# v's projection as seven half-size products per column group, interleaved last row pairs, and an earlier code projection

## What was changed

1. v is computed in seven products of half the contraction depth (four matmuls each) per group of 128 token columns, in place of eight such halves. The sums of hT's blocks (`T1`, `T2`, `VT3`, `VT4`) and of the weights (three in `s56` and `w1`, one in `VS3`) are made by VectorE. Products 1, 6, 7 and 4 accumulate in one bank, and 5 and 3 in another; ScalarE copies the bank to SBUF after 1, 5 and 6, and VectorE adds those copies to the bank after 2, 7 and 3.
2. `fill_a` puts v's 14 pairs of products first and ten of r's groups after them; `fill_b` has two empty places. The short matmuls of the chain take banks 4 to 7 only.
3. In the first feed-forward layer, and in the last tile's second, the down projection's row pairs 2 and 3 are interleaved, both with the plan that had been row pair 3's: five products of each, then the two last of each. The squares of row pairs 2 and 3 are summed chunk by chunk, and the first chunk's norm sum is placed after row pair 2's sixth product.
4. The code projection stands ahead of k's second chunk, whose evictions move from VectorE to ScalarE.

```diff
-DOWN_BANKS = [(6, 7, 2, 3, 5), (0, 1, 4, 5, 7)]
+DOWN_BANKS = [(6, 7, 2, 3, 6), (0, 1, 4, 5, 7)]
...
-    if i < 3:
-        return STEADY
-    return SUMS_EARLY if layer == 1 and t + 1 < NT else FIRST_CHUNK_EARLY
+    if layer == 1 and t + 1 < NT:
+        return SUMS_EARLY if i == 3 else STEADY
+    return FIRST_CHUNK_EARLY if i >= 2 else STEADY
+
+
+def down_steps(t, layer):
+
+    steps = [(i, pos) for i in range(4) for pos in range(7)]
+    if down_plan(t, layer, 3) is FIRST_CHUNK_EARLY:
+        steps[14:] = [(i, pos) for part in (range(5), range(5, 7)) for i in (2, 3) for pos in part]
+    return steps
...
+V_ORDER = (1, 5, 6, 2, 7, 3, 4)
+
+
 def fill_a():
-    first = [("v", blk, nh) for blk in range(4) for nh in range(2)]
-    rest = [("v", blk, nh) for blk in range(4, 8) for nh in range(2)]
-    return first + [("r", m, 0) for m in range(8)] + rest
+    products = [(u, n) for u in range(4) for n in V_ORDER]
+    return [("v",) + tuple(products[i:i + 2]) for i in range(0, 28, 2)] + [("r", m, 0) for m in range(8)] + [
+        ("r", m, 1) for m in range(2)]
 
 
 def fill_b():
-    return [("r", m, 1) for m in range(8)] + [("gate", m, s) for m in range(8) for s in range(2)]
-
-
-def v_signal(blk, nh):
-    return "v_act" if (blk + nh) % 2 == 0 else "v_dve"
+    items = [("r", m, 1) for m in range(2, 8)] + [("gate", m, s) for m in range(8) for s in range(2)]
+    return items[:8] + [None] + items[8:17] + [None] + items[17:]
...
+    VT3 = [over(f"VT3{i}", xbuf[1 - i], 16, [128, 4, SUB], F16) for i in range(2)]
+    VT4 = [over(f"VT4{i}", xbuf[1 - i], 20, [128, 4, SUB], F16) for i in range(2)]
+    VS3 = [over(f"VS3{i}", xbuf[1 - i], 24, [128, 4, SUB], F16) for i in range(2)]
+    vcp = [{n: over(f"vcp{n}{i}", xbuf[1 - i], home, [128, SUB], F32) for n, home in ((1, 28), (5, 30), (6, 6))}
+           for i in range(2)]
...
-                load(("v", t, nh), win_d[2 + nh], ("v", t, 7, nh))
+                load(("v", t, nh), win_d[2 + nh], ("v", t, 3, (2, 4)[nh]))
+            a0, b0, a1, e, b1 = order
+            last_reader[a0] = ("v", t, 3, 6)
+            order[:] = [b0, a1, a0, e, b1]
+            turn[0] = 0
...
-            for i in range(4):
-                for n, bank, fresh, _ in down_plan(t, l, i):
+            for i, pos in down_steps(t, l):
+                for n, bank, fresh, _ in down_plan(t, l, i)[pos:pos + 1]:
...
-                    if i == 3 and n == 5 and down_plan(t, l, 3) is FIRST_CHUNK_EARLY:
+                    if i == 2 and n == 5 and down_plan(t, l, 3) is FIRST_CHUNK_EARLY:
                         ones("mix" if l == 0 else "fin", t, 0, NORM_BANK)
...
+                if s == 1:
+                    code(t)
                 for m in range(4):
-                    proj(("k", t, m, s), ("k", t, m, s), wk_, m, 8, hT, s)
-            wc = v3(weights("code", t), 8, 32)
-            for s in range(2):
-                b = ring()
-                group(("code", t, s), b, ("code", t, s),
-                      [(banks[b][32 * (kc % 4):32 * (kc % 4) + 32, :], wc[:, kc, :], hT[:, kc, sl(s)], kc < 4, kc >= 4)
-                       for kc in range(8)], adds=True)
+                    proj(("k", t, m, s), ("k" if s == 0 else "k_act", t, m, s), wk_, m, 8, hT, s)
+
+            small_turn = [0]
+
+            def other():
+
+                small_turn[0] += 1
+                return 4 + (small_turn[0] - 1) % 4
+
+            def v_product(u, n):
+                w0, w1 = (v3(slots_h[SLOT.get(("v", t, nh), 0)], 8, 512) for nh in range(2))
+                s56 = v3(slots_h[SLOT.get(("q", t), 0)], 8, 512)
+                side, w = {1: (hT[:, 0:4, sl(0)], w0[:, 0:4]), 5: (T1, s56[:, 0:4]), 6: (T2, s56[:, 4:8]),
+                           2: (hT[:, 4:8, sl(0)], w0[:, 4:8]), 7: (VT3[t % 2], w1[:, 0:4]),
+                           3: (hT[:, 4:8, sl(1)], VS3[t % 2]), 4: (VT4[t % 2], w1[:, 4:8])}[n]
+                if u == 0:
+                    if n == 1:
+                        weights("v", t, 0)
+                    elif n == 4:
+                        weights("v", t, 1)
+                        pe.wait_ge(S["vt"], at("vt", t, 4))
+                    elif n in (5, 6, 7, 3):
+                        pe.wait_ge(S["vw"], at("vw", t, n))
+                        if n != 3:
+                            pe.wait_ge(S["vt"], at("vt", t, {5: 1, 6: 2, 7: 3}[n]))
+                b = {1: u % 2, 6: u % 2, 7: u % 2, 4: u % 2, 5: 2 + u % 2, 3: 2 + u % 2}[n] if n != 2 else other()
+                reader = {1: ("v_cp", t, u, 1), 5: ("v_cp", t, u, 5), 6: ("v_cp", t, u, 6), 2: ("v_dve", t, u, 2),
+                          7: ("v_dve", t, u, 7), 3: ("v_dve", t, u, 3), 4: ("v_act", t, u)}[n]
+                fresh = n in (1, 5, 2)
+                group(("v", t, u, n), b, reader,
+                      [(banks[b], side[:, kc, u * 128:(u + 1) * 128], w[:, kc, :], fresh and kc == 0, kc == 3) for kc in range(4)],
+                      adds=not fresh)
...
-                b = ring()
+                b = other()
...
-                pe.wait_ge(S["v_act"], at("v_act", t, c, c % 2))
-                pe.wait_ge(S["v_dve"], at("v_dve", t, c, 1 - c % 2))
+                if c == 0:
+                    pe.wait_ge(S["v_act"], at("v_act", t, 3))
+                    pe.wait_ge(S["v_dve"], at("v_dve", t, 3, 3))
...
+            places = [(i, c) for i in range(4) for c in range(2)]
+            if down_plan(t, l, 3) is FIRST_CHUNK_EARLY:
+                places[4:] = [(2, 0), (3, 0), (2, 1), (3, 1)]
+            for i, c in places:
...
+                if s == 1:
+                    for m in range(4):
+                        key = ("k", t, m, s)
+                        act.wait_ge(S["mm"], at("mm", *key))
+                        act.activation(out=kT[:, m, sl(s)], in_=banks[BANK.get(key, 0)], func=AF.Copy).then_inc(
+                            S["k_act"], tick("k_act", t, m, s))
+
+            def v_product(u, n):
+                key = ("v", t, u, n)
+                if n in (1, 5, 6):
+                    act.wait_ge(S["mm"], at("mm", *key))
+                    if u > 0:
+                        act.wait_ge(S["v_dve"], at("v_dve", t, u - 1, {1: 2, 5: 7, 6: 3}[n]))
+                    act.activation(out=vcp[t % 2][n][:], in_=banks[BANK.get(key, 0)], func=AF.Copy).then_inc(
+                        S["v_cp"], tick("v_cp", t, u, n))
+                elif n == 4:
+                    act.wait_ge(S["mm"], at("mm", *key))
+                    act.activation(out=vT[:, u, 512:1024], in_=banks[BANK.get(key, 0)], func=AF.Copy).then_inc(
+                        S["v_act"], tick("v_act", t, u))
...
+        def chunk_summed(kind, t, c):
+            dve.wait_ge(S["sq"], at("sq", kind, t, c, 2))
+            dve.tensor_tensor(out=sqraw[:, c, 0, :], in0=sqraw[:, c, 0, :], in1=sqraw[:, c, 1, :], op=ALU.add).then_inc(
+                S["half"], tick("half", kind, t, 2, c))
+            dve.wait_ge(S["half"], at("half", kind, t, 2, c))
+            dve.tensor_tensor(out=sqacc[:, c], in0=sqacc[:, c], in1=sqraw[:, c, 0, :], op=ALU.add).then_inc(
+                S["sqsum"], tick("sqsum", kind, t, 2, c))
...
+            scaled("mix", t, 1)
+            for m in range(4):
+                key = ("k", t, m, 0)
+                dve.wait_ge(S["mm"], at("mm", *key))
+                dve.tensor_copy(out=kT[:, m, sl(0)], in_=banks[BANK.get(key, 0)]).then_inc(S["k"], tick("k", t, m, 0))
+            b11, b12, b21, b22 = hT[:, 0:4, sl(0)], hT[:, 0:4, sl(1)], hT[:, 4:8, sl(0)], hT[:, 4:8, sl(1)]
+            for c in range(2):
+                dve.wait_ge(S["h"], at("h", "mix", t, c, 7))
+            dve.tensor_tensor(out=T1[:], in0=b12, in1=b11, op=ALU.subtract).then_inc(S["vt"], tick("vt", t, 1))
+            dve.wait_ge(S["vt"], at("vt", t, 1))
+            dve.tensor_tensor(out=T2[:], in0=b22, in1=T1[:], op=ALU.subtract).then_inc(S["vt"], tick("vt", t, 2))
+            dve.tensor_tensor(out=VT3[t % 2][:], in0=b22, in1=b12, op=ALU.subtract).then_inc(S["vt"], tick("vt", t, 3))
+            dve.wait_ge(S["vt"], at("vt", t, 2))
+            dve.tensor_tensor(out=VT4[t % 2][:], in0=b21, in1=T2[:], op=ALU.subtract).then_inc(S["vt"], tick("vt", t, 4))
             for s in range(2):
                 key = ("code", t, s)
                 dve.wait_ge(S["mm"], at("mm", *key))
                 dve.tensor_scalar(out=aT[:, sl(s)], in0=banks[BANK.get(key, 0)], scalar1=small[:, O_ROW:O_ROW + 1],
                                   scalar2=None, op0=ALU.add).then_inc(S["code"], tick("code", t, s))
+            w0, w1 = (v3(slots_h[SLOT.get(("v", t, nh), 0)], 8, 512) for nh in range(2))
+            s56 = v3(slots_h[SLOT.get(("q", t), 0)], 8, 512)
+            for nh in range(2):
+                i = SLOT.get(("v", t, nh), 0)
+                dve.wait_ge(S[f"slot{i}"], at(f"slot{i}", "v", t, nh))
+            dve.wait_ge(S["mm"], at("mm", "q", t, 3, 1))
```

(67 more changed lines are left out.)

## The program it belongs to

```python
x = x + 0.5 * swiglu(rmsnorm(x), ffn1_w1, ffn1_w3, ffn1_w2)
h = rmsnorm(x)
q, k, v, r, a_code, u, ga, gb = split_cols(h @ w_in, IN_SIZES)   # 512,512,1024,1024,16,512,1024,1024
log_a = log_sigmoid(a_code @ w_alpha + b_alpha) / 16
o = gla_chunked(q * 128**-0.5, k, v, log_a)    # 4 heads, S_t = diag(a_t) S_{t-1} + k_t^T v_t, o_t = q_t S_t
y_a = (rmsnorm(o) * silu(r)) @ w_up_a
y_b = pooling_mixer(u) @ w_up_b
x = x + (sigmoid(ga) * y_a + sigmoid(gb) * y_b) @ w_mix_out
x = x + cross_attention(rmsnorm(x), rmsnorm(mem))
x = x + 0.5 * swiglu(rmsnorm(x), ffn2_w1, ffn2_w3, ffn2_w2)
out = rmsnorm(x)
```

## Baseline

| What | before |
|---|---|
| time, median of 3 | 3016.4 us |
| the profiled execution | 3018.44 us, span 3016.9 us on its slowest core (the eight: 2989.3 to 3016.9 us) |
| TensorE (PE) busy | 2959.5 us, 98%, 14630 matmuls |
| VectorE (DVE) busy | 1906.8 us, 63% |
| ScalarE (ACT) busy | 1132.7 us, 38% |
| chain that ended last | PE 94%, DVE 3%, DMA 2%, issue 1% |
| decay chain's stretch, 2524 to 2570 us | PE 46.00, DVE 24.80, ACT 24.95 of 46.00 us |
| the chunked attention behind it, 2570 to 2625 us | PE 55.00, DVE 40.99, ACT 35.32 of 55.00 us |
| a VectorE subtraction of 128x2048 f16 | 1.2 us |
| the end | last update ends near 2999.7, scalings of the first chunk 2999.58 to 3004.96, of the second 3004.88 to 3010.26 us |

### Its profile

The page is one execution under the profiler, slowest core; times in us unless marked ns, Lnnn a source line. Parts: engine busy times, 40 slices in busy tenths (PEclk is TensorE's granted clock), DMA queues, the critical chain, the costliest instruction groups (busy, mean ns, idle before and its releaser), DMA issues.

```text
span 3016.9 us, 44757 instructions; the slowest of 8 cores (2989.3 to 3016.9 us)
## 1 busy us (share of the span) xinstructions
PE 2959.5 (98%) x14630; PEld 1384.3 (46%) x14630; DVE 1906.8 (63%) x2705; ACT 1132.7 (38%) x1608; POOL 184.6 (6%) x299
## 2 busy tenths in 40 slices
PE   7999999999999999999999999999999999999997
PEld 3544454444444455444444445444444444544443
DVE  3126477667687447667758646766757754676674
ACT  3121353454134145245324235435423414524431
POOL 1000000100000000010000000010000000001000
PEclk8889999999999999999999999999999999999999
DMA  9579542524874544424445453343445453522343
GB/s 182 93 140 210 110 80 47 150 46 83 203 158 120 120 68 80 120 57 74 131 121 117 149 99 71 57 126 56 84 149 124 115 134 60 95 70 57 69 115 119
DMA packets 47561, 321.19 MB, mean 106 GB/s; under 512 B 5808, under 2 KB 6512, under 8 KB 12144
## 3 DMA queue, kind: packets, MB, share of 16 engines
q0 software_dynamic: 37696, 258.23, 42.7%
q1 hardware_dynamic: 9648, 60.10, 5.5%
HBM read 452.79 MB, written 42.21 MB: 164 GB/s over the span
## 4 chain that ended last, share of the span: by engine, by line
PE 94%; DVE 3%; DMA 2%; issue 1%; ACT 0%; DVEq 0%; SPq 0%; ACTq 0%; POOLq 0%
PE psum_all L662 92%; DMA sb_sloth<-ffn_w 1%; PE psum_all L717 1%; PE psum_all L675 1%; DVE sb_hT L1437 0%; DVE sb_xbuf L1440 0%; DMA sb_xbuf<-x 0%; DVE sb_hT L1440 0%; DVE ov_ga_hi L1878 0%; DVE ov_pwA L1846 0%; DVE ov_pwB L1851 0%; DVE ov_dfT L1855 0%; DVE ov_t L1874 0%; DVE ov_nmx L1896 0%; DVE sb_xbuf L1608 0%
## 5 line engine op out<-in xcount | busy, mean ns | idle before, releaser
L662 PE MATMUL psum_all<-sb_hT,sb_sloth 128*128 128x512 f16 x6368 | 1442.5, 384 | 12.5 <-DMA sb_sloth<-ffn_w 12.2
L662 PEld LDWEIGHTS psum_all<-sb_hT,sb_sloth 128*128 128x128 f16 x6368 | 621.9, 99 | 765.4 <-issue 94.3
L662 PE MATMUL psum_all<-ov_T,sb_sloth 128*128 128x512 f16 x1512 | 346.9, 379 | 0.2
L662 PE MATMUL psum_all<-ov_gated,sb_sloth 128*128 128x512 f16 x1408 | 315.1, 379 | 0.0
L1608 DVE SCALAR_TENSOR_TENSOR sb_xbuf<-psum_all,sb_xbuf 128x512 f32<-128x512 f32 x237 | 161.8, 689 | 236.8 <-PE psum_all L662 236.3
L1123 ACT ACTIVATE ov_sqraw<-sb_xbuf 128x1024 bf16<-128x1024 f32 x64 | 65.0, 1051 | 469.4 <-DVE sb_xbuf L1608 469.4
L1511 DVE TENSOR_TENSOR ov_scratch<-psum_all,ov_scratch 128x1024 f32<-128x1024 f32 x126 | 153.6, 1224 | 121.4 <-PE psum_all L662 120.9
L662 PEld LDWEIGHTS psum_all<-ov_T,sb_sloth 128*128 128x128 f16 x1512 | 147.5, 98 | 179.6 <-issue 16.0
L1445 DVE TENSOR_TENSOR ov_gated<-psum_all,ov_sl 128x512 f16<-128x512 f32 x163 | 111.3, 687 | 177.3 <-PE psum_all L662 143.3
L662 PEld LDWEIGHTS psum_all<-ov_gated,sb_sloth 128*128 128x128 f16 x1408 | 137.8, 98 | 166.1
L1111 ACT ACTIVATE ov_sq<-sb_xbuf 128x2048 bf16<-128x2048 f32 x42 | 79.9, 1909 | 319.5 <-DVE sb_xbuf L1887 243.7
(11 more groups left out here) (204 smaller groups left out, 3237.4 us busy)
## 6 DMA issues: line engine op xcount, KB each, us to landing
sb_sloth<-ffn_w POOLq DMA_DIRECT2D x88, 1024.0 KB, 8.7
sb_sloth<-w_in POOLq DMA_DIRECT2D x44, 1024.0 KB, 9.4
sb_sloth<-w2k POOLq DMA_DIRECT2D x42, 1056.0 KB, 5.4
w2k<-sb_sloth SPq DMA_DIRECT2D x16, 1056.0 KB, 12.1
sb_xbuf<-x SPq DMA_DIRECT2D x14, 1024.0 KB, 17.8
out<-sb_xbuf SPq DMA_DIRECT2D x14, 1024.0 KB, 5.1
sb_sloth<-ffn_w POOLq DMA_DIRECT2D x16, 704.0 KB, 9.5
sb_slot<-w_up_a POOLq DMA_DIRECT2D x8, 1024.0 KB, 8.6
```

The lines of the kernel that those rows point to most:

```text
L662: ins = pe.matmul(o, a, r, start=first, stop=last, skip_group_check=adds)
```

## A guess before measuring

TensorE was taken to bound the kernel; about 25 us saved, less about 5 us of stalls and 1 us for empty places, gave 19 us off 3016.4, 2997 us, set a little lower at 2994 us, range 2974 to 3014 us.

## Timing with the edit

Change in run time: +1.3%.

The changed kernel is slower: it takes 1.0129 times the time of the kernel before (95% interval 1.0073 to 1.0186), about 39 us on 3017.8 us. The median of its four runs is 3101.95 us (3038.24 to 3360.37); the profiled execution took 3044.47 us. Ratios with an interval leave out the executions in which one half of the chip ran slowed, while medians are of all executions; in the first four experiments, which ran on another chip, every execution had a lower clock (the kernel before took 3167.19 us there), so they have no such ratio, only times of that chip are compared, and the argument rests on stretches of their traces that ran at full clock.

A forecast was written before the change was run, and what follows sets the result against it.

The forecast's parts named there:

- The interleaving: After the down projection: TensorE's wait for the first scaled chunk, 6.7 us, 1.7 us per tile, shrinks by 6.5 us.
- The norm itself: Down projection's end: about three more products of 2.4 us stand behind the first chunk's norm sum, hiding the wait.
- The end: At the kernel's very end: the second chunk's scalings no longer queue behind the first's, 1.4 us off.
- The seven products: v and decay chain: 64 fewer matmuls, 13.8 us off; stalls of 0.45 us at 16 places, about 5 us likely.
- The empty places: Attention loop: two empty places may cost 1 us.
- The code projection: Wait for the code, 3.1 us, goes because k's second chunk, 7 us of matmuls, covers the eviction.

The follow-up runs named there:

- the first four experiments: Changed kernel with rows in order: 3189.61 us; k's slot freed earlier: 3174.89 us; r on banks 0 to 3: 3176.85 us; last two plus earlier scalings: 3152.36 us.

## Looking back

### Why the prediction was wrong

Forecast were 2994 us and a small gain; the kernel came out 1.3% slower. The main cause is the interleaving of the last row pairs of the down projection: put alone into the kernel before, it takes 1.0103 times the time (interval 1.0059 to 1.0148), of the 1.0129 of the whole change. It makes k's weights late. Us per stretch below are of core 5 and added over the four tiles.

- **The interleaving: 6.5 us off were forecast, about 26 us came on top. This is the step that failed.** The forecast took away the wait of 1.7 us per tile for the first chunk's norm, as that chunk's norm sum comes earlier, and had no term for when the weight slots come free. The slot (a place in SBUF for one block of weights) that k's weights go to was held by row pair 2, which the new order reads almost to the end, so the load started 4 us ahead of the end of the down projection in place of 17, and it takes about 10 us. TensorE waited 23.6 us in all in place of 6.7, and ran the first 16 matmuls behind each wait in 5.1 to 6.5 us in place of 3.6 (9 us more over four tiles), at a granted clock of 0.54 in the last tile. With only k's slot exchanged for one that comes free earlier, the wait fell from between 5.2 and 6.5 us to 1.67 us in the three tiles that were changed, and the slow matmuls went with it.
- **The norm itself would not have been early either.** The forecast had about three more products behind the norm sum; the traces have three in place of one, so it comes two products earlier. Its factor was ready 6 us ahead of the scalings, which stood behind the last updates in VectorE's program order. With the scalings moved ahead in that order as well, the wait vanished in the three tiles. The Trainium skill, "PSUM — Partial Sum Buffer", section "Engine vs sequencer instructions", calls the queues of ScalarE, VectorE and GpSimd strict FIFO; the trace agrees, with a factor ready at 2494.0 us and scalings from 2500.4 us.
- **The end: 1.4 us off were forecast, nothing came,** as there too the first chunk's scalings stayed behind the last updates: the second chunk's scalings start 6.1 us behind the last matmul of the down projection before and after (2998.8 to 3004.9 us, 3027.3 to 3033.4 us).
- **Banks: no term at all was forecast, about 18 us came.** The change puts the short matmuls of the decay chain on PSUM banks 4 to 7, but the groups of r (eight matmuls each) between them still go round all eight. Short matmuls and r groups then wait for each other's evictions, 0.8 to 1.4 us four times per tile. With r kept to banks 0 to 3 the chain's four stretches fell from 226.9 to 209.0 us and those waits were gone.
- **The seven products: right in what goes and nearly in the total of their stalls, the latter by luck.** 64 matmuls are gone, 13.8 us by the forecast's 0.215 us each. Stalls of 5 us likely and 7 at most were forecast; with r on banks 0 to 3 and the row pairs in order the chain is 7.1 us longer than before. But they were forecast as 0.45 us at 16 places, where product 4 has to wait for the addition behind product 7. The trace lists such a stall once per tile, 0.73 us and 2.9 us in all; another 1.5 us stand before product 6, and the rest is not traced to a place.
- **The empty places: 1 us was forecast, 8 us came.** The chain holds as many long matmuls as before, so the 13.8 us had to show in the attention behind it, which is only 4.9 us shorter as changed and 5.7 us with r on banks 0 to 3 and the row pairs in order. Of the 8.9 and 8.1 us that are missing, the traces put 7.1 and 6.4 us to two waits per tile that stand where a place is empty, for `osum` and for `rsn` (the norm of the heads). No run filled these places, so this cause is read from where the waits stand, not tested.
- **The code projection: 3.1 us off, as forecast.** The wait for it is gone from TensorE's waits.

The sum on core 5: 16.9 us of wait, 5.5 us from the mixer's start to the chain (slow matmuls less the code's wait, in the main), 25.9 us in the chain, 4.9 us less in the attention, together 43 us. The span is 48 us longer there, and of the other 5 us, 2.4 us are longer waits for VectorE's updates of x (9.1 us in place of 6.7 on that core) and the rest is not traced; the ratio stands for 39 us. With the row pairs in order and r on banks 0 to 3, the rest of the change took 0.9964 times the time of before (0.9907 to 1.0021): a gain from the products, as placed here, is not shown.

### What to carry to other kernels

Before the order of matmuls is changed, list for every weight slot the last product that reads it and the load that waits for it; moving a last reader towards the end moves the next stage's load with it, and here a load of 10 us cost more than the 1.7 us wait that was to be hidden. When one set of users of PSUM gets banks of its own, take the other set off those banks too. Where a wait is to vanish because its data come earlier, check the program order of the engine that does the last step, as an early factor is worth nothing to a scaling that stands behind late updates.

### What the hardware showed that was not expected

- A wait costs more than its length. Behind 5.2 to 6.5 us of idle TensorE the next 16 matmuls took 5.1 to 6.5 us, at granted clocks of 0.54 to 0.70 in the four tiles, so mostly at the 1.2 GHz level; behind the old idle time of 1.7 us they took 3.6 us at 1.00, the 2.4 GHz level. So four waits that grew by 16.9 us cost about 26 us. The Trainium skill, "TensorE: Matmul & The Clock Gate", section "HAM oscillation — how this bites in real kernels", describes matmuls that start cold behind waits for a DMA; these traces agree.
- The releaser named beside a wait can hide a later one. The profile put all four waits of the changed kernel to VectorE's scaling, which was waited for as well. But in the last tile the first scaling had ended near 2501.2 us, and TensorE started at 2504.9 us. The load itself was named only in tile 0 of a kernel in which k's slot was changed for the other tiles, with 6.9 us.
